# Attention stage: the softmax denominators go ahead of the maxima on SyncE, the normalising product goes ahead of the key loads on GpSimd, and VectorE takes the reciprocal

## The edit

SyncE's order within a head's phase is changed. `den_out` of head m-1 comes first, before the maxima of head m+1; `den_back` stands between the two halves of the former `tops_out`; `recip_out` and `recip_back` come before `ntop_out` and `ntop_back`; `store` comes right behind `ntop_back`; and the load of the biases of head m+3 comes last. GpSimd computes `normalise` before it loads the keys and sorts the biases, and the second of a pair's three value loads before both. The inversion leaves GpSimd, where it was a power of -1, and becomes VectorE's `reciprocal` at g = 4. VectorE's `meet` goes from g = 6 to g = 7. The constant tile `minus_one` is dropped.

```diff
-    OUT_AT, IN_AT, MEET_AT = 1, 18, 6
+    OUT_AT, IN_AT, MEET_AT = 1, 18, 7
...
-            def tops_out(h, b):
+            def dilated_out(h, b):
 
                 sp.wait_ge(front_free, 2 + scores_end[h])
                 for p in (1, 2):
                     sp.dma_start(token_order(scr["tops"][p:p + 1, :], p), top[:, b, col_at[p]:col_at[p] + 16],
                                  allow_slow_non_contiguous=True).then_inc(top_written, 16)
+
+            def tops_out(h):
                 sp.wait_ge(front_free, 3 + place["out", h, 0])
                 sp.dma_start(scr["tops"][0, :].rearrange("(t i) -> t i", i=P), top_t[:, :]).then_inc(top_written, 16)
...
             def phase(m, b, pair):
 
+                if m >= 1:
+                    den_out(m - 1, 1 - b)
                 if m + 1 < H:
-                    tops_out(m + 1, 1 - b)
-                    if m >= 1:
-                        den_out(m - 1, 1 - b)
+                    dilated_out(m + 1, 1 - b)
+                if m >= 1:
+                    den_back(m - 1)
+                if m + 1 < H:
+                    tops_out(m + 1)
                     tops_back(m + 1)
+                if m >= 1:
+                    recip_out(m - 1)
+                    recip_back(m - 1, 1 - b)
+                if m + 1 < H:
                     ntop_out(m + 1, 1 - b)
                     ntop_back(m + 1, 1 - b)
-                elif m >= 1:
-                    den_out(m - 1, 1 - b)
+                if m >= 1:
+                    store(m - 1, 1 - b)
                 if m + 3 < H:
                     load_bias(m + 3)
-                if m >= 1:
-                    den_back(m - 1)
-                    recip_out(m - 1)
-                    recip_back(m - 1, 1 - b)
-                    store(m - 1, 1 - b)
                 if b == 0 and m >= 1:
                     load_gate(pair)
...
-            def invert(h):
-                pool.wait_ge(den_moved, 64 * h + 32)
-                pool.tensor_tensor(den_in[:, :], den_in[:, :], minus_one[:, :], ALU.pow).then_inc(recip_done, 1)
...
+                if h % 2 == 1 and h + 1 < H:
+                    pool.wait_ge(mixed, NG * h + 4)
+                    load_v(pool, 2, (h + 1) // 2)
+                if h >= 1:
+                    normalise(h - 1, (h - 1) % 2)
                 if h + 3 < H:
                     pool.wait_ge(ntop_loaded, 32 * (h + 2))
                     load_k(h + 3)
                     sort_bias(h + 3)
                 if h % 2 == 1 and h + 1 < H:
-                    pool.wait_ge(mixed, NG * h + 4)
-                    load_v(pool, 2, (h + 1) // 2)
-                if h >= 1:
-                    invert(h - 1)
-                if h % 2 == 1 and h + 1 < H:
                     pool.wait_ge(mixed, NG * h + 12)
                     load_v(pool, 1, (h + 1) // 2)
-                if h >= 1:
-                    normalise(h - 1, (h - 1) % 2)
             apply_gate(H - 1, 1, H // 2 - 1)
-            invert(H - 1)
             normalise(H - 1, 1)
...
+            def invert(h):
+
+                dve.wait_ge(den_moved, 64 * h + 32)
+                dve.reciprocal(den_in[:, :], den_in[:, :]).then_inc(recip_done, 1)
+
             def mix(h, b, pair=0, more=True, meets=True):
                 for g in range(NG + 1):
+                    if g == 4 and h >= 1:
+                        invert(h - 1)
                     if g == MEET_AT and meets:
                         meet(h + 1, 1 - b)
...
             for h in range(H):
                 mix(h, h % 2, h // 2, more=h + 2 < H, meets=h + 1 < H)
+            invert(H - 1)
```

More of the change, by code:

```diff
@@ L967, in attend @@
         den_in = sb("den_in", [P, 16])
-        minus_one = sb("minus_one", [P, 16])
         front = [ctx.enter_context(nc.psum_tensor(f"front{b}", [P, 512], F32)) for b in range(2)]
@@ L1105, in _ @@
             load_gate(0)
-            tops_out(0, 0)
+            dilated_out(0, 0)
+            tops_out(0)
             tops_back(0)
@@ L1172, in _ @@
             pool.memset(with_axes(v_in[:, 0, 0:1], [[VW, 3], [P + 1, TILES + 1]], HD - 1), 1.0).then_inc(ones_set, 1)
-            pool.memset(minus_one[:, :], -1.0).then_inc(ones_set, 1)
-            pool.wait_ge(ones_set, 4)
+            pool.wait_ge(ones_set, 3)
             for p in (2, 1, 0):
```

## What the kernel has to compute

```python
PATTERNS = ((128, 1), (512, 4), (2048, 16))          # window, dilation

def _dilated_attn_prompt(q, k, v, rel_bias):
    for w, d in PATTERNS:                             # _band_attn: softmax over the band, with its log-sum-exp
        L = s // d
        o, lse = _band_attn(_to_residue(q, d), _to_residue(k, d), _to_residue(v, d), w // d, d, rel_bias)
        ...
    return _merge(outs, lses)                         # weights: softmax of the log-sum-exps

def _mixer_output(x, o_attn, g, y_ssd, z, ssd_norm_w, w_out):
    a = o_attn * silu(g)
    s = _rmsnorm(y_ssd * silu(z), ssd_norm_w)
    return x + concatenate([a, s]) @ w_out
```

## The kernel as it stood

| | |
|---|---|
| time, median of 3 | 2787.58 us (2783.99 to 2791.46) |
| the profiled execution's own time | 2793.09 us |
| span of its profile | 2791.1 us |
| mean granted TensorE clock | 0.964 |
| TensorE matmuls, busy | 2577.9 us (92%) |
| VectorE busy | 1242.0 us (44%) |
| ScalarE busy | 1000.6 us (36%) |
| GpSimd busy | 887.4 us (32%) |
| 1440 to 2090 us (most of the attention): TensorE, VectorE, ScalarE, GpSimd busy | 583.11, 410.08, 473.11, 256.99 us of 650 |

### Its profile

How to read it: one execution, slowest core, us unless ns; L and a number is a source line. 1 busy time by engine, 2 the same in 40 slices (tenths; PEclk the granted TensorE clock), 3 DMA queues, 4 the chain that set the end, 5 groups by cost and what they waited for, 6 DMA issues and landing times. The chain is left out here.

```text
span 2791.1 us, 44438 instructions
## 1 busy us (share of the span) xinstructions
PE 2577.9 (92%) x16598; PEld 2262.0 (81%) x16598; DVE 1242.0 (44%) x3366; ACT 1000.6 (36%) x2053; POOL 887.4 (32%) x683
## 2 busy tenths in 40 slices
PE   6999999999999999999779898989954999977999
PEld 6999999999998888888478898988843888856675
DVE  3345555434200003453356676766625666634321
ACT  3322222222211111111177787877734554422100
POOL 1055455431211213130104434344341444432510
PEclk9999999999999999999889999999986999988999
DMA  4233444566324325111525555656326666636851
GB/s 163 88 79 104 109 126 142 154 187 190 94 75 155 124 108 184 60 46 45 183 98 164 148 166 147 167 156 186 94 72 213 192 201 205 186 127 241 295 180 64
DMA packets 203328, 399.09 MB, mean 143 GB/s; under 512 B 60963, under 2 KB 120531, under 8 KB 189268
## 3 DMA queue, kind: packets, MB, share of 16 engines
q1 hardware_dynamic: 159220, 229.77, 27.5%
q0 software_dynamic: 38160, 145.83, 15.9%
q10 hardware_dynamic: 5760, 20.97, 2.2%
HBM read 276.72 MB, written 141.93 MB: 150 GB/s over the span
## 5 line engine op out<-in xcount | busy, mean ns | idle before, releaser
L118 PE MATMUL bank<-w_hi,hT_hi 128*128 128x256 f32 x1792 | 506.9, 283 | 6.0 <-ACT stage L573 3.2
L120 PE MATMUL bank<-w_hi,hT_lo 128*128 128x256 f32 x1792 | 503.7, 281 | 0.0
L119 PE MATMUL bank<-w_lo,hT_hi 128*128 128x256 f32 x1792 | 502.1, 280 | 0.0
L1281 PE MATMUL obank<-turned_p,v_in 128*128 128x128 f32 (+1 forms) x1632 | 324.2, 333 | 44.7 <-ACT turned_p L1440 30.8
L118 PEld LDWEIGHTS bank<-w_hi,hT_hi 128*128 128x128 f32 x1792 | 337.6, 188 | 6.8 <-ACT stage L573 3.4
L120 PEld LDWEIGHTS bank<-w_hi,hT_lo 128*128 128x128 f32 x1792 | 338.0, 189 | 0.0
L119 PEld LDWEIGHTS bank<-w_lo,hT_hi 128*128 128x128 f32 x1792 | 337.5, 188 | 0.0
L1281 PEld LDWEIGHTS obank<-turned_p,v_in 128*128 128x128 f32 x1632 | 258.8, 197 | 64.5 <-ACT turned_p L1440 34.0
L1402 ACT ACTIVATE score<-score,ntop_sb 128x256 f32<-128x256 f32 (+1 forms) x768 | 290.3, 457 | 2.3 <-DMA ntop_t<-ntop 2.3
L417 POOL TENSOR_TENSOR w_hi<-w_raw,zero 128x256 fp32r<-128x256 f32 (+1 forms) x80 | 102.5, 1281 | 543.4 <-PE bank_s L120 288.7
L118 PE MATMUL bank<-hT_hi,w_hi 128*128 128x512 f32 (+1 forms) x672 | 265.9, 396 | 0.0
(11 more groups left out here) (321 smaller groups left out, 5295.8 us busy)
## 6 DMA issues: line engine op xcount, KB each, us to landing
qk<-xc_in SPq DMA_DIRECT2D x64, 512.0 KB, 5.0
w_raw<-w_in POOLq DMA_DIRECT2D x26, 1024.0 KB, 7.7
q_st<-qk POOLq DMA_DIRECT2D x16, 1024.0 KB, 9.6
k_hi<-qk POOLq DMA_DIRECT2D x16, 1024.0 KB, 5.2
k_lo<-qk POOLq DMA_DIRECT2D x16, 1024.0 KB, 7.5
v_in<-v_r POOLq DMA_DIRECT2D x16, 1024.0 KB, 9.2
cum_all<-cum SPq DMA_DIRECT2D x16, 1024.0 KB, 9.4
xcT<-xc SPq DMA_DIRECT2D x12, 1024.0 KB, 3.9
```

Of the source, the lines that this page charges most:

```text
L118: pe.matmul(out, lhs_hi(k), rhs_hi(k), start=k == 0, stop=False)
L119: pe.matmul(out, lhs_hi(k), rhs_lo(k), start=False, stop=False)
L120: last = pe.matmul(out, lhs_lo(k), rhs_hi(k), start=False, stop=k == KT - 1)
L1281: last = pe.matmul(obank[m["bank"]][:, m["col"]:m["col"] + m["n"]], v_in[:, p, (P + 1) * m["v"][1] + P * b:(P + 1) * m["v"][1] + P * b + P ...
```

## On the chip

The kernel now needs 1.6% less time.

The changed kernel took 2744.16 us (median; 2743.85 to 2745.62) against 2786.14 us before on the same chip: a ratio of 0.9843, 95% interval 0.9823 to 0.9863, so 42 us faster, where 30 were forecast. The profiled spans differ by 47.1 us (2791.1 and 2744.0 us), and all of it lies in the attention: its first issue by SyncE stands 0.6 us later than before, the first one of the next stage 47.4 us sooner.

A forecast was written before the change was run, and what follows sets the result against it. TensorE was taken to bound the attention, nearly always busy apart from 38.4 us of gaps. The terms 22 + 8 + 4 + 2.5 - 6 gave about 30 us off 2787.58 us: 2757 us predicted, range 2744 to 2782.

The forecast's parts named there:

- the higher clock of TensorE: Attention stretches with gaps, where TensorE's granted clock fell to 0.69: fewer gaps would give another 4 us, an estimate.
- ScalarE's wait for the store: ScalarE's first copy into the sums, 50.0 us in ten waits: about 22 of TensorE's 24.8 us gaps would go.
- VectorE's waits for the maxima: VectorE waiting 23.1 us for the maxima coming back: 8 of TensorE's 13.6 us gaps behind VectorE would go.
- The remark that SyncE would start each phase free: Start of each head's phase: SyncE has no late store to issue, which helps the maxima too; no separate size.
- The stage's end: End of the attention stage: the 2.90 us inversion stands alone; a reciprocal of 16 columns gives back about 2.5 us.
- The new wait at g = 4: VectorE at g = 4: denominators may still be under way behind the maxima's scattered writes; 6 us charged for all heads.
- the way to the other side: Denominators miss g = 4 by about 4 us every head; 15 heads at 3 us leave about 2795 us; slower: 0.07.

## Looking back

### Why the prediction was right in its mechanism and too small in its sum

The forecast named the right waits. The step that failed is the size of one term of its sum: the higher clock of TensorE, counted at 4 us, gave back 14.2 us.

The main cause: before the change each head's store, and in every second head a load of the gate, left SyncE at about the moment the next head began. ScalarE, which needs the store's buffer at step g = 2, then waited for the store (50.0 us in ten heads), and VectorE for the maxima, which SyncE sends behind these transfers (23.1 us in eight places); 36.7 of the 38.4 us of TensorE's gaps behind the two engines stand at these waits. After the change the store leaves some 15 to 20 us and the gate load 12 to 15 us before that moment; both waits are gone, and 8.1 us of the gaps are left. Putting just these two transfers back at the head's end brought the time to 1.0023 of the kernel before (1.0009 to 1.0037), with everything else as changed but for the biases' load, which went ahead of them; putting only the store back there cost somewhat under half of the gain (2764.98 us), and delaying the store by less, so that it still lands in time, nothing (2743.05 us).

So the store's part is shown, and so is that the new orders gain nothing with both transfers at the head's end. How the gate load cost the old order is read from its trace alone: with both transfers put back VectorE stood for the denominators (51.5 us), which the new order sends first, and hardly for the maxima (4.0 us). Nor is the gate load's early place the only thing that helped the maxima: their meeting also moved one step later, about 1.8 us (a head of 38 us in 21 steps), and by that alone some 13 of the 23.1 us would have gone, an estimate from the eight waits.

**Point by point.**

- ScalarE's wait for the store (50.0 us in ten heads) was named as the source of TensorE's gaps behind ScalarE, and 22 of those 24.8 us were to go. The wait went altogether; the gaps fell to 7.2 us, 17.6 us less. Of what is left, 6.8 us stand in two places at a new wait that was not foreseen: ScalarE waits 35.0 us for the negated maxima, which now stand behind the inverted denominators.
- VectorE's waits for the maxima (23.1 us) were tied to TensorE's other gaps, 8 of 13.6 us to go. The gaps went from 13.6 to 0.9 us. The remark that SyncE would start each phase free was the larger half of the story: the store put back at the head's end took the time from 0.9843 to 0.9898 of before, the gate load put back behind it took it on to 1.0023. The gate load alone was not put back.
- The clock was counted at 4 us, "an estimate" given without a working. This is the term that was mis-sized most, and the step that failed. TensorE's busy time for the same matmuls fell by 14.2 us (2577.9 to 2563.7 us): before, ten windows of 10 us between 1510 and 1940 us had a granted clock from 0.68 to 0.98, at the gaps; after, from 1440 to 1980 us, none. A clock of 0.50, as in the window from 2070 to 2080 us before, in which TensorE has no matmul, is the lower of its two levels, 1.2 of 2.4 GHz; a window in between has some of both. The Trainium skill, page TensorE: Matmul & The Clock Gate, section on HAM oscillation, says that a wait between pieces of work can send the engine back to the lower clock, each time anew; the trace agrees, with the clock down at one gap after another before the change, and 14.2 us given back where the gaps went.
- The stage's end was to give 2.5 us, for the inversion. From the sending of the last denominators to the next stage it gave 5.1 us: 2.9 between their read-back and the sending of the inverses, where the inversion stands, and 2.5 between their sending and their read-back, where no store goes ahead of them any more.
- The new wait at g = 4 was charged with 6 us, and as the way to the other side with about 45 us. VectorE waited 5.3 us for the denominators in three places, 2.9 us of it after the last matmul, and TensorE stood 0.9 us behind VectorE's copies and 2.8 us behind its work on the scores. The mechanism itself is real: with the store put back at the head's end VectorE waited 29.9 us for the denominators in 14 places, and with the gate load put back as well 51.5 us, with TensorE 23.7 us behind its work on the scores.

By the two profiles: 17.6 + 12.7 from the gaps, less 3.7 for new ones ahead of the scores (that group's idle time grew from 1.3 to 5.0 us), plus 14.2 from the clock and 5.1 from the end make 45.9 of the 47.1 us. The profiled execution before was 2793.09 us, 7 us above its median, so the medians differ by 42 us and not by 47; which terms the other executions have smaller is not known. Against the forecast's 30.5 us the profiles' sum has 15.4 us more: 10.2 by the clock, 6 by the charge at g = 4 that did not fall due, 4.7 by VectorE's gaps and 2.6 by the stage's end, less 4.4 by ScalarE's gaps and the 3.7 us of new ones.

**The inversion's part.** 16 inversions of 2.9 us make 47 us, by which the profiles differ, and this is a coincidence. The reciprocal alone, in the old orders, took the time to 0.9957 of before, some 12 us less; the new orders with the old inversion took it to 0.9903. The two nearly add up to the whole (0.43 and 0.97% of 1.57%), and what is missing lies within the intervals. In the new order the inversion costs by a way of its own: the maxima wait behind it, and with 2.9 us instead of 0.25 us there ScalarE's wait for them rose from 35.0 to 61.1 us and TensorE's gaps behind ScalarE to 27.3 us. Sending the maxima ahead of the inverses instead, with the inversion still on GpSimd, brought ScalarE's wait down to 22.4 us, but the product came later, VectorE waited 25.9 us for biases that GpSimd sorts behind it, and no gain clear of noise was left (0.9987, 0.9972 to 1.0002). So in the new orders the inversion lies on a path with next to no slack on either side.

Not tried alone: GpSimd's order of before with the rest as changed, the meeting of the maxima at its old step, and the gate load at the head's end with the store early.

### What to carry to other kernels

When one engine issues everything in one order, ask what stands in its queue at the moment the next round begins: transfers that nobody waits for yet, but that fall there, are paid for by the small round trips behind them. An order that is better on average moves the tight spot to whatever now stands second; price the wait that appears there as well as the one that goes. And where a gap on TensorE closes, add the matmuls that ran at the lower clock after it, by the difference in busy time, to the gap itself: here 14.2 us on top of some 30 us of gaps.

### What the runs showed of the hardware

- A short transfer took longer when a large one had been issued just ahead of it by the same engine. Before the change the negated maxima were read back 1.4 us after they had been sent in ten of thirteen heads (1522.92 to 1524.35, for one). After it they took 3.7 to 7.1 us in the twelve heads where the broadcast of the inverses (512 KB) had been issued 0.6 to 4.8 us ahead of them (1708.56 to 1714.07, for one), and 1.4 and 2.2 us in the two heads where it had been issued 9.1 us ahead. The Trainium skill, page DMA: Bandwidth & Descriptors, section Queues, rings and completion order, says that on each DMA engine a ring's descriptors are consumed in order; the trace agrees, as far as these intervals show it.
- VectorE's reciprocal of 128 x 16 numbers took 249 ns, GpSimd's power of -1 of the same tile 2926 ns (medians of 16 each).
